# Distances of the gated linear levels on GpSimd instead of VectorE

### Which function is being tuned?

```python
def chunk_gated_linear_attn(q, k, v, log_f):
    # o_t = S_t^T q_t with S_t = diag(exp(log_f_t)) S_(t-1) + k_t v_t^T
    ...
    b = jnp.cumsum(log_f, axis=2)
    rel = jnp.exp(jnp.where(causal, b[:, :, :, None] - b[:, :, None, :], -jnp.inf))
    scores = jnp.einsum('bntshk,bnshk->bnhts', q[:, :, :, None] * rel, k)
    o_intra = jnp.einsum('bnhts,bnshv->bnthv', scores, v)
    ...
    o_inter = jnp.einsum('bnthk,nbhkv->bnthv', q * jnp.exp(b), s_prev)
    return (o_intra + o_inter).reshape(bsz, seq, nh, dv)
```

### What does the change do?

The two subtractions of each level move from VectorE to GpSimd. GpSimd starts on a tile when the scan is done, and forms the distances of a level as soon as the slot that it writes has been used by the level four before (VectorE signals `placed` after that level's last placement). VectorE keeps everything else in its order.

```diff
--- before.py
+++ after.py
@@ -671,6 +671,8 @@
         root, sq_used = sem("root"), sem("sq_used")
         to_dve, to_act = Ring(st, nc, "dve_bank", S.bank, [0, 1, 2, 3]), Ring(st, nc, "act_bank", S.bank, [4, 5, 6, 7])
         NL = len(LEVELS)
+        placed, pool_step = sem("placed"), sem("pool_step")
+        halves = lambda ap, l: ap.rearrange("p (b h j) -> p b h j", h=2, j=LEVELS[l])
         with nc.Block() as block:
             @block.tensor
             def _(pe):
@@ -757,6 +759,21 @@
                         act.sem_inc(root, 1)
                     outs_before += len(outs)
 
+            @block.gpsimd
+            def _(pool):
+                tt = nc.gpsimd.tensor_tensor
+                for n in range(len(tiles)):
+                    pool.wait_ge(cum_ready, 2 * n + 1)
+                    for l in range(NL):
+                        before = n * NL + l - 4
+                        if before >= 0:
+                            pool.wait_ge(placed, before + 1)
+                        m, c, x = LEVELS[l], halves(cum[:, :], l), halves(scaled[:, l % 4, :], l)
+                        edge = c[:, :, 0, m - 1:m].broadcast_to([P, T // (2 * m), m])
+                        tt(x[:, :, 0, :], edge, c[:, :, 0, :], ALU.subtract).then_inc(pool_step, 1)
+                        pool.wait_ge(pool_step, n * NL + l + 1)
+                        tt(x[:, :, 1, :], c[:, :, 1, :], edge, ALU.subtract).then_inc(dist, 1)
+
             @block.vector
             def _(dve):
                 step = Steps(dve, dve_step)
@@ -765,15 +782,6 @@
                 step(v.tensor_scalar(S.z[:, 0, :], S.z[:, 0, :], GLA_DK ** -0.5, None, ALU.mult), q_scaled)
                 for n, (s, q, k, dk, val, v0, vw, mask, outs, nw) in enumerate(tiles):
                     heads = P // dk
-                    halves = lambda ap, l: ap.rearrange("p (b h j) -> p b h j", h=2, j=LEVELS[l])
-
-                    def distance(l):
-
-                        m, c, x = LEVELS[l], halves(cum[:, :], l), halves(scaled[:, l % 4, :], l)
-                        edge = c[:, :, 0, m - 1:m].broadcast_to([P, T // (2 * m), m])
-                        step(v.tensor_tensor(x[:, :, 0, :], edge, c[:, :, 0, :], ALU.subtract))
-                        step(v.tensor_tensor(x[:, :, 1, :], c[:, :, 1, :], edge, ALU.subtract), dist)
-
                     def times(l):
                         dve.wait_ge(exped, n * NL + l + 1)
                         x, kk, qq = halves(scaled[:, l % 4, :], l), halves(k, l), halves(q, l)
@@ -789,8 +797,6 @@
                     step(v.tensor_tensor_scan(cum[:, :], S.carry128[:, :], S.log_decay[:, n, :], 0.0, ALU.mult, ALU.add), cum_ready)
                     ends = blocks4(cum[:, :])
                     step(v.tensor_tensor(blocks4(k_out[:, :]), ends[:, :, P - 1:P].broadcast_to([P, 4, P]), ends, ALU.subtract), cum_ready)
-                    distance(0)
-                    distance(1)
                     for h in range(heads):
                         b = to_dve.take(dve)
                         step(v.tensor_tensor(blocks4(scores[:, h, :]), blocks4(b), over(S.ident[:, :], 4), ALU.mult), to_dve.freed)
@@ -799,11 +805,11 @@
                     step(v.tensor_tensor(k_out[:, :], k, k_out[:, :], ALU.mult), qk_ready)
                     for l in range(NL):
                         times(l)
-                        if l + 2 < NL:
-                            distance(l + 2)
                         if l:
                             place(l - 1)
+                            dve.sem_inc(placed, 1)
                     place(NL - 1)
+                    dve.sem_inc(placed, 1)
                     dve.sem_inc(scored, 1)
                     per = HALF // vw
                     for c0 in range(0, NT, per):
```

### Where does the old version spend its time?

The page is one execution under the profiler, slowest core; times in us unless marked ns, Lnnn a source line. Parts: engine busy times, 40 slices in busy tenths (PEclk is TensorE's granted clock), DMA queues, the critical chain, the costliest instruction groups (busy, mean ns, idle before and its releaser), DMA issues. The chain is left out here.

```text
span 3360.4 us, 38923 instructions
## 1 busy us (share of the span) xinstructions
PE 2844.2 (85%) x13653; PEld 2274.8 (68%) x13654; DVE 1774.0 (53%) x2149; ACT 1239.0 (37%) x1560; POOL 74.7 (2%) x84
## 2 busy tenths in 40 slices
PE   6975579889996989655778799999999999989996
PEld 5864468368875477543764687787777877877765
DVE  2266564332234122674733588797734477944445
ACT  2232321032222122323210477686633366844341
POOL 1000000000000000000000000000000010000001
PEclk8965558889998999555878799999999999999998
DMA  3300000033321222000002598797845578955541
GB/s 93 88 1 1 0 1 26 38 107 95 99 88 51 81 68 63 1 1 0 1 26 86 188 343 325 292 393 288 334 141 176 184 261 323 362 198 183 176 158 74
DMA packets 251705, 454.96 MB, mean 135 GB/s; under 512 B 26778, under 2 KB 95606, under 8 KB 250870
## 3 DMA queue, kind: packets, MB, share of 16 engines
q1 hardware_dynamic: 240134, 444.43, 37.0%
q0 software_dynamic: 1440, 5.24, 0.4%
q10 hardware_dynamic: 9808, 1.11, 0.2%
HBM read 443.41 MB, written 7.34 MB: 134 GB/s over the span
## 5 line engine op out<-in xcount | busy, mean ns | idle before, releaser
L2334 DVE TENSOR_TENSOR experts_w_lo<-expert_raw,experts_w_hi 128x1024 fp32r<-128x1024 f32 x672 | 789.0, 1222 | 191.5 <-ACT experts_w_hi L2141 179.1
L2141 ACT ACTIVATE experts_w_hi<-expert_raw 128x1024 fp32r<-128x1024 f32 x672 | 688.8, 1057 | 327.8 <-PE bank L1893 311.1
L1891 PE MATMUL bank<-experts_w_hi,experts_xg_hi 128*128 128x512 f32 x1120 | 458.7, 410 | 83.2 <-DVE experts_w_lo L2334 48.0
L1892 PE MATMUL bank<-experts_w_lo,experts_xg_hi 128*128 128x512 f32 x1120 | 448.6, 400 | 0.0
L1893 PE MATMUL bank<-experts_w_hi,experts_xg_lo 128*128 128x512 f32 x1120 | 447.7, 400 | 0.0
L1891 PEld LDWEIGHTS bank<-experts_w_hi,experts_xg_hi 128*128 128x128 f32 x1120 | 218.1, 195 | 142.5 <-DVE experts_w_lo L2334 55.8
L1893 PEld LDWEIGHTS bank<-experts_w_hi,experts_xg_lo 128*128 128x128 f32 x1120 | 217.5, 194 | 47.9
L1892 PEld LDWEIGHTS bank<-experts_w_lo,experts_xg_hi 128*128 128x128 f32 x1120 | 218.4, 195 | 43.9
L1891 PE MATMUL bank<-experts_w_hi,experts_hT_hi 128*128 128x512 f32 x560 | 220.7, 394 | 3.7 <-DVE experts_hT_lo L2350 3.7
L1893 PE MATMUL bank<-experts_w_hi,experts_hT_lo 128*128 128x512 f32 x560 | 218.9, 391 | 0.0
L1892 PE MATMUL bank<-experts_w_lo,experts_hT_hi 128*128 128x512 f32 x560 | 218.5, 390 | 0.0
(11 more groups left out here) (460 smaller groups left out, 4112.8 us busy)
## 6 DMA issues: line engine op xcount, KB each, us to landing
expert_raw<-moe_w_gate_in SPq DMA_DIRECT2D x112, 1024.0 KB, 8.0
expert_raw<-moe_w_up_in SPq DMA_DIRECT2D x112, 1024.0 KB, 8.7
expert_raw<-moe_w_down_in SPq DMA_DIRECT2D x112, 1024.0 KB, 8.3
ahead<-w_in_in SPq DMA_DIRECT2D x22, 1024.0 KB, 5.1
dense_raw<-ffn_w_gate_in SPq DMA_DIRECT2D x22, 512.0 KB, 3.9
dense_raw<-ffn_w_up_in SPq DMA_DIRECT2D x22, 512.0 KB, 3.9
dense_raw<-ffn_w_down_in SPq DMA_DIRECT2D x22, 512.0 KB, 3.3
ahead<-w_out_in SPq DMA_DIRECT2D x8, 512.0 KB, 5.1
```

What stands on the lines that cost most here:

```text
L1891: mm(o, x_hi, w_hi[:, s, cols], start=start, stop=False)
L1892: mm(o, x_hi, w_lo[:, s, cols], start=False, stop=False)
L2141: f(w_hi[:, j % PARTS, :], raw[:, j // 2, (j % 2) * HP:(j % 2 + 1) * HP], ACT.Copy).then_inc(hi_ready, 1)
L2334: tt(w_lo[:, j % PARTS, :], raw[:, j // 2, (j % 2) * HP:(j % 2 + 1) * HP], w_hi[:, j % PARTS, :].bitcast(F32), ALU.subtract).then_inc(lo_r ...
```

### How long did it take before?

| what | value |
|---|---|
| time, median of 3 runs | 3354.43 us (3350.9 to 3358.72) |
| the profiled execution | 3362.21 us, span 3360.4 us |
| busy TensorE matmul / VectorE / ScalarE / GpSimd, share of span | 85% / 53% / 37% / 2% |
| gated linear stage, from first scan, layers 0 and 1 | about 209 us and 1372 us |
| L774, L775 (distances) VectorE, 128x256 | 42 of each, median 426 ns |
| L780, L781 (products by k, q) VectorE, 128x256 | 42 of each, median 425 ns |
| L743 (exponential) ScalarE, 128x512 | mean 630 ns |
| L786 (place) VectorE, 128x512 | mean 729 to 731 ns |
| L696, TensorE idle before it, all tiles | 70.3 us, 70.1 of them ended by L781 |
| VectorE tensor-tensor of 128x1024 (L2334) | mean 1222 ns |
| GpSimd memset of 128x1 | 98 ns |

### What happened to the run time?

About level: a run takes 0.32% more time than it did.

The kernel with the change takes 3365.15 us (median of 20 runs, 3347.31 to 3373.32), the kernel before 3352.16 us (20 runs, 3342.3 to 3364.26): ratio 1.0032, 95% interval 1.0017 to 1.0046, so 6 to 15 us slower. The two profiled executions tell the opposite, 3359.86 us after and 3362.21 us before: both lie inside the spread of their kernel, and on opposite sides of its median.

What follows compares the result with a forecast made beforehand. VectorE bounds two-head tiles; TensorE's banks pace four-head tiles' last placements. Four two-head tiles at 1.2 us (5 us) plus 2 to 3 us for each of two four-head tiles give about 10 us less: 3345 us, range 3328 to 3370.

Steps and rivals of the forecast that it cites:

- The rest of the span shifts along.: Stages outside the changed gated linear tiles: they only move earlier, leaving the total about 10 us less.
- VectorE and GpSimd take turns, placements run free: Gated linear levels: the engines alternate where VectorE reads two SBUF tensors, and overlap in placements, which read PSUM.
- The size of the gain in the stage: Gated linear tiles of both layers: 5 us from four two-head tiles, 2 to 3 us from each four-head tile, about 10 us.
- what comes back of the 0.92 us that leave VectorE in a level: Two-head tile: GpSimd's next distance meets VectorE's next product, returning about 0.7 us in each of three levels.
- A two-head level: Level of a two-head tile: from 3.37 to 3.15 us, three times; 1.2 us a tile with the start.
- a four-head level: Level of a four-head tile: 4.63 us against 4.85, with less waiting at the end, 2 to 3 us a tile.
- the start: Start of a two-head tile: eight subtractions mix with k_out, q_in and first products, more comes back; 0.5 us gained.
- The price of a subtraction: GpSimd distance of 256 elements: estimated 0.66 us, scaled from 2.34 us for 1024; 1.4 to 1.5 us a level.
- The other side: Gated linear tiles: held-up placements or a 1 us finely strided subtraction lose 2 to 4 us a tile, about 3370 us; slower 0.26.

### Why was the prediction wrong?

The prediction was 3345 us, 10 us less than before. The kernel became about 11 us slower (3365.15 us against 3352.16, ratio 1.0032, 1.0017 to 1.0046).

**The main cause.** The later stages start earlier, and the recurrence of layer 1 then runs at a lower TensorE clock. This recurrence (RWKV-7) is another mixer, which the change does not touch; it runs behind the windowed attention, which follows the changed stage. It takes 187.2 and 187.3 us in both traces of the changed kernel, at a mean granted clock of 0.71 to 0.72 of 2.4 GHz, and 175.1 and 174.8 us in both of the kernel before, at 0.78, with the same instructions: 12.3 us lost, against about 4.4 us that the two changed stages gain. That leaves 8 us, inside the measured 6 to 15. Three edited kernels show that the cause is when the stages start and not GpSimd. The kernel before with 1.4 us of useless VectorE work behind each gated linear stage became 0.36% slower (1.0017 to 1.0055), its recurrence of layer 1 taking 187.2 us. The changed kernel with 1.8 us of such work behind each stage lost its whole loss: ratio to before 0.9989 (0.9972 to 1.0006), recurrence 174.5 us. With that work in layer 1 alone it took 3354.45 us, where the changed kernel took 3366.35 beside it.

**What goes with it.** In 16 cases (eight traces, two layers) the windowed attention ahead of the recurrence goes with the length that follows: at a mean granted clock of 0.50 the recurrence took 174.5 to 175.4 us (6 cases), with at least one short stretch at 2.4 GHz (mean 0.54 or more) 187.2 to 191.1 us (10 cases). The attention itself takes 45 to 46 us either way. In layer 1:

| kernel | gated linear stage, us | attention's clock | recurrence, us |
|---|---|---|---|
| before, two traces | 173.0, 173.0 | 0.50, 0.50 | 175.1, 174.8 |
| changed, with 1.8 us behind the stage in both layers; in layer 1 only | 172.8, 172.8 | 0.50, 0.50 | 174.5, 175.1 |
| changed, GpSimd released earlier | 162.9 | 0.50 | 174.7 |
| changed, two traces | 170.8, 170.8 | 0.54, 0.54 | 187.2, 187.3 |
| before, with 1.4 us behind the stage | 174.6 | 0.54 | 187.2 |

The order is not one of length: stages of 162.9 and of 172.8 to 173.0 us are followed by the short recurrence, stages of 170.8 and 174.6 us by the long one. The Trainium skill, TensorE: Matmul & The Clock Gate, section "What's actually happening", says that the block that sets the clock looks at activity in a window that runs freely and does not restart with the kernel; the traces agree as far as they go, since the unchanged kernel's recurrence of layer 0 took 188.7 us at 0.71 in one execution and 175.4 us at 0.79 in another, and work of 1.4 or 1.8 us ahead of the attention turned one length into the other in layer 1. It is shown that such a shift makes and undoes the loss, with GpSimd's work as it was; each edited kernel has one trace. It is not the pause of TensorE ahead of the attention, which the useless work lengthens: it is 8.0 us in the kernel before and in the one with the earlier release (recurrence 175 us) and 8.0 us in the changed kernel (187 us), 9.5 us with 1.4 us of work (187 us) and 10.0 us with 1.8 us (175 us). Why one start meets the lower clock and another does not is not shown. In the changed kernel TensorE was busy for 27.70 of 30 us at 0.50 and the clock did not rise.

**"The rest of the span shifts along."** This is the step that failed. It held for the attention (45.4 us before and after) and the projection of layer 1 (160.3 and 160.7), not for the recurrence of layer 1 (175.1 and 187.2). The page before already carried the hint. Its row of the granted clock, in tenths for 40 slices of 84 us, is below 9 in the recurrences (5, 8, 8 in slices 6 to 8 for layer 0, 8 and 7 in slices 20 and 21 for layer 1), and the two took 188.7 and 175.1 us in that one execution:

```profile
PEclk8965558889998999555878799999999999999998
```

**VectorE and GpSimd take turns, placements run free.** Right. With GpSimd subtracting at the same time, a product of 425 ns took 880. With GpSimd released for its next level at the start of VectorE's placements instead of at their end, the products took 425 to 426 ns in the median again, the placements stayed at 0.75 us each, the kernel took 3330.89 us, and the stages shrank from 170.8 and 170.8 us to 164.1 and 162.9. The Trainium skill, SBUF — State Buffer, section "Who interferes with whom", calls the port pair that VectorE and GpSimd share an exclusive lock, and has a VectorE instruction with two SBUF inputs contend with a GpSimd instruction that reads SBUF. The trace agrees: a product that was issued 0.01 us behind a 0.61 us subtraction lasted 0.88 us and ended 0.28 us behind it.

**The size of the gain in the stage.** Too large: 10 us forecast for both layers, 4.4 us measured (173.0 to 170.8 us in each layer, in the pairs of traces with equal granted clock). The term that was off is what comes back of the 0.92 us that leave VectorE in a level: 0.7 us assumed, but both products are held up (0.88 - 0.43 and 0.72 - 0.43, 0.75 us together), and the signal to GpSimd costs VectorE another 0.11, so 0.86 of the 0.92 us returned. A two-head level fell from 3.37 to 3.30 us, not 3.15, and a four-head level from 4.88 to 4.82, where 4.85 to 4.63 was forecast. In the two-head tile the start made up for part of it (1.0 us gained, 0.5 forecast), and the tile gained 0.6 to 1.0 us for a forecast of 1.2. In the four-head tile nothing did: it gained 0.3 to 0.4 us for 2 to 3, as its first placements wait for TensorE's banks in any case.

**The price of a subtraction.** About right: 0.66 us estimated, 612 ns where GpSimd is not held up, the finely strided ones included; the medians of the two subtractions are 613 and 675 ns. The other side that was named, 3370 us through held-up placements or slow strided subtractions, has nearly the measured time and not its mechanism.

**Left open.** Layer 0 meets either length of the recurrence in the kernel before (188.7 and 175.4 us) and met the long one in both traces of the changed kernel (187.5, 191.1); two traces of each do not tell whether the change shifts those odds too. The expert stage took 1495.0 and 1495.6 us in two executions (one of the kernel before, one of its variant with the useless work) and 1485.6 to 1488.5 in the other six, which hid the loss in the first pair of traces; its cause was not looked for. The dense stage took 396.6 us in the first trace of the kernel before and 400.6 in the second, so its 400.4 us after the change is no effect of it.

### What carries over to other kernels?

Work moved to GpSimd to relieve VectorE came back almost in full here where VectorE multiplied two SBUF tensors at that moment (0.86 of 0.92 us a level), and was free where VectorE copied from PSUM; so release GpSimd at the start of such a run of copies, not at its end (3331 against 3365 us here, of which about 15 us is the stages). When a stage is shortened by a few microseconds, compare the length and the granted clock of every later stage before crediting or blaming the edit, and try a small useless wait: if it moves the time by far more than its own length, as here, look for the difference in the clock of later stages before putting it down to the work that was moved. A single pair of traces can have the wrong sign; here it read 2 us faster for a kernel that is 11 us slower.

### What did the runs show of the hardware?

A useless wait of 1.8 us in a 3.4 ms kernel made it 12 us faster, and one of 1.4 us twice made another 12 us slower. TensorE stayed at 1.2 GHz (0.50) from 30 to 60 us into the recurrence while busy for 27.70 of the 30 us, and was granted 0.86 in the same part of the stage in the kernel before. GpSimd's subtraction of 128x256 takes 612 ns with long runs and with single-element strides alike, and beside VectorE placements that read PSUM neither is slowed (0.61 and 0.75 us each).
